# A hybrid decoder layer on eight cores: new places for the small pieces between the FFN groups

## The edit

The table `PLACES` gets new numbers for passes 3 to 17, and partly for the joint pass and for pass 2. No instruction is added or taken away but one wait: loads of tile 2 now wait for the squares of tile 0. The core of the diff (pass 12 and what is left out of the others are redone in the same manner; of pass 16 new numbers are shown, its old ones are those of pass 15):

```diff
--- before
+++ after
 PLACES = {
 ...
     3: {
-        "yr": [.1, 1.1, 2.1, 3.1, 4.1, 5.1, 6.1, 7.1], "zst": [2.15, 4.15, 6.15, 8.15], "sq mx": [1.2, 2.2, 3.2, 4.2,
-        5.2, 6.2, 7.2, 8.2], "fin mx": [10.3], "nr mx": [11.3, 12.3, 13.3, 14.3], "hst": [15.3], "lp": [16.4, 17.4,
-        18.4, 19.4], "cv": [17.4, 17.41, 19.4, 19.41, 22.4, 22.41, 24.4, 24.41], "xb": [18.4, 20.4, 23.4, 25.4], "lg":
-        [19.4, 21.4, 24.4, 26.4], "lm": [19.45, 21.45, 24.45, 26.45], "ix": [20.4, 22.4, 25.4, 27.4], "ls": [20.45,
-        22.45, 25.45, 27.45], "hs": [21.4, 23.4, 26.4, 28.4], "yend": [.02], "yn": [.03], "xload": [12.2, 13.2, 14.2,
-        15.2, 16.2, 17.2, 18.2, 19.2], "hg": [22.3], "xcopy": [5.2, 24.2, 28.2], "sq f": [16.5, 17.5, 18.5, 19.5,
-        20.5, 21.5, 22.5, 23.5], "fin f": [25.5], "nr f": [26.5, 27.5, 28.5, 29.5]},
+        "yr": [.01, .86, 1.92, 2.88, 4.05, 4.05, 7.05, 8.1], "zst": [1.31, 2.55, 3.75, 9.75], "sq mx": [1.8, 3.01,
+        4.02, 5.02, 6.03, 7.04, 7.54, 9.05], "fin mx": [9.89], "nr mx": [10.2, 11.94, 12.53, 13.87], "hst": [17.3],
+        "lp": [15.91, 16.98, 17.84, 21.33], "cv": [16.4, 16.41, 19.41, 19.42, 22.65, 22.67, 24.58, 24.77], "xb":
+        [17.6, 20.3, 23.4, 26.6], "lg": [19.5, 21.79, 25.13, 27.71], "lm": [19.85, 22.55, 25.65, 28.25], "ix": [19.2,
+        21.96, 25.97, 27.67], "ls": [21.05, 23.95, 27.05, 29.85], "hs": [22.4, 28.55, 30.9, 30.9], "yend": [.52],
+        "yn": [.41], "xload": [10.1, 10.82, 12.24, 12.24, 13.27, 14.29, 15.32, 16.94], "hg": [7.26], "xcopy": [8.94,
+        22.68, 23.07], "sq f": [15.6, 17.76, 18.92, 20.08, 21.24, 22.5, 23.56, 24.72], "fin f": [25.8], "nr f":
+        [24.94, 27.12, 27.86, 29.56]},
     11: {
-        "yr": [.1, 1.1, 2.1, 3.1, 4.1, 5.1, 6.1, 7.1], "zst": [2.15, 4.15, 6.15, 8.15], "sq mx": [1.2, 2.2, 3.2, 4.2,
-        5.2, 6.2, 7.2, 8.2], "fin mx": [10.3], "nr mx": [11.3, 12.3, 13.3, 14.3], "hst": [15.3], "lp": [16.4, 17.4,
 ...
-        15.2, 16.2, 17.2, 18.2, 19.2], "q": [.4, .4, 1.4, 1.4], "k": [1.4], "v": [2.4], "hl": [2.4], "sc": [3.9, 5.9,
-        7.9, 9.9, 11.9, 13.9, 15.9, 17.9], "ex": [5.45, 7.45, 9.45, 11.45, 13.45, 15.45, 17.45, 19.45], "nm": [6.46,
-        8.46, 10.46, 12.46, 14.46, 16.46, 18.46, 20.46], "tr": [8.47, 10.47, 12.47, 14.47, 16.47, 18.47, 20.47,
-        22.47], "pv": [11.48, 15.48, 19.48, 23.48], "gp": [10.5, 12.5, 14.5, 16.5], "yc": [12.5, 14.5, 16.5, 18.5],
-        "sq ln": [19.55, 19.55, 19.55, 19.55], "fin ln": [20.55], "nr ln": [21.56, 21.56], "sq la": [26.57, 26.57,
 ...
+        "yr": [.01, .01, .01, .01, .01, .01, .77, 2.73], "zst": [1.85, 2.92, 4.49, 8.32], "sq mx": [.03, .13, .95,
+        1.45, 1.45, 1.95, 2.37, 2.95], "fin mx": [7.1], "nr mx": [11.1, 11.91, 13.59, 13.78], "hst": [18.11], "lp":
 ...
+        "sc": [2.87, 3.1, 6.49, 8.75, 11.64, 13.58, 15.52, 17.46], "ex": [3.25, 4.65, 9.05, 11.65, 13.55, 15.65,
+        18.05, 19.65], "nm": [5.26, 5.46, 10.16, 12.76, 14.76, 16.76, 18.76, 20.66], "tr": [6.47, 7.57, 12.47, 14.87,
+        16.47, 18.87, 21.07, 23.97], "pv": [11.18, 16.28, 20.08, 24.28], "gp": [10.3, 10.7, 12.31, 13.85], "yc":
+        [10.2, 14, 16.7, 17.8], "sq ln": [18.85, 19.85, 19.85, 19.85], "fin ln": [20.95], "nr ln": [21.36, 22.82],
+        "sq la": [25.57, 25.57, 26.57, 27.47], "fin la": [30.7], "nr la": [30.9, 30.9], "hg": [11.17], "sq f": [21.36,
 ...
     13: {
-        "yr": [.1, 1.1, 2.1, 3.1, 4.1, 5.1, 6.1, 7.1], "zst": [2.15, 4.15, 6.15, 8.15], "sq mx": [1.2, 2.2, 3.2, 4.2,
 ...
+        "yr": [.01, .01, .01, .01, .01, .15, .31, .62], "zst": [4.45, 4.45, 7.95, 9.05], "sq mx": [2.5, 3.3, 4.1,
+        4.91, 5.7, 5.7, 5.7, 6.5], "fin mx": [6.7], "nr mx": [11.3, 11.84, 12.25, 12.92], "hst": [14.88], "lp": [16.4,
+        17.4, 18.4, 19.3], "cv": [16.4, 16.41, 19.4, 20.41, 22.4, 22.41, 24.4, 24.41], "xb": [17.4, 20.44, 23.58,
 ...
     14: {
-        "yr": [.1, 1.1, 2.1, 3.1, 4.1, 5.1, 6.1, 7.1], "zst": [2.15, 4.15, 6.15, 8.15], "sq mx": [1.2, 2.2, 3.2, 4.2,
 ...
+        "yr": [.11, .11, .22, 1.26, 3.38, 3.75, 4.44, 6.56], "zst": [3.57, 4.76, 8.09, 9.61], "sq mx": [2.96, 3.54,
+        3.55, 3.72, 3.94, 5.36, 5.91, 6.34], "fin mx": [9.6], "nr mx": [10.27, 10.47, 11.66, 12.87], "hst": [30.9],
+        "lp": [13.7, 17.34, 17.4, 20.52], "cv": [17.4, 17.41, 18.35, 19.46, 21.28, 21.29, 22.47, 23.43], "xb": [19.1,
 ...
     15: {
-        "yr": [.1, .1, .1, 1.1, 1.1, 1.1, 2.1, 2.1], "zst": [1.15, 2.15, 2.15, 3.15], "sq mx": [1.2, 1.2, 1.2, 2.2,
-        2.2, 2.2, 3.2, 3.2], "fin mx": [4.3], "nr mx": [4.3, 4.3, 5.3, 5.3], "hst": [5.4], "lp": [6.4, 7.4, 8.4, 9.4],
 ...
-        30.6, 30.6], "fin f": [30.7], "nr f": [30.8, 30.8, 30.8, 30.8]},
+        "yr": [.11, .22, .82, 1.27, 1.37, 1.37, 2.52, 2.52], "zst": [.01, .81, 1.71, 1.81], "sq mx": [.3, .97, 1.41,
+        1.41, 1.41, 2.54, 2.54, 2.54], "fin mx": [4.4], "nr mx": [4.4, 4.85, 5.5, 5.95], "hst": [6.1], "lp": [6.2,
 ...
+        30.1, 30.1, 30.2], "fin f": [30.9], "nr f": [30.9, 30.9, 30.9, 30.9]},
     16: {
 ...
+        "yr": [.01, .01, .01, .4, 1, 1, 2, 2], "zst": [.31, 1.95, 3.95, 4.25], "sq mx": [1.19, 1.3, 1.3, 1.3, 2.3,
+        2.7, 2.7, 3.1], "fin mx": [4.5], "nr mx": [4, 4.2, 4.76, 4.76], "hst": [4.5], "lp": [6.4, 8.19, 9.29, 12.47],
 ...
+        30.9, 30.9, 30.9, 30.9], "fin f": [30.9], "nr f": [30.9, 30.9, 30.9, 30.9]},
     17: {
-        "yr": [.1, 1.1, 2.1, 3.1, 4.1, 5.1, 6.1, 7.1], "zst": [2.15, 4.15, 6.15, 8.15], "yend": [.02], "yn": [.03]},
+        "yr": [1.8, 2.91, 8.44, 10.77, 16.05, 16.11, 18.59, 20.41], "zst": [12.43, 24.05, 25.34, 29.67], "yend":
+        [.01], "yn": [.01]},
 }
 ...
             def xload(t, m):
                 if x_before(t) is not None:
                     sp.wait_ge(*S["hn"]["mx", x_before(t), m])
+                elif t == 2:
+                    sp.wait_ge(*S["osq"]["f", 0, m])
                 if t - 2 >= SAVE0:
                     sp.wait_ge(*S["zst%d%d" % (t % 2, m // 2)][t - 2])
                 sp.dma_start(out=x_of(t)[:, m, :], in_=xs[t][:, NT * m:NT * (m + 1)]).then_inc(*S["xld%d%d" % (t % 2, m)](t))
```

More of the change, by code:

```diff
@@ L41 @@
     0: {
-        "sq f": [.11, .11, .51, .51, .51, .51, .51, .61], "fin f": [.7], "nr f": [.01, .01, .01, .01], "sq f 2":
-        [39.1, 39.91, 40.22, 40.36, 40.79, 43.06, 43.11, 44.48], "fin f 2": [55.4], "nr f 2": [48.67, 55.31, 56.71,
-        57.39], "xload": [.61, .61, 2.34, 4.03, 4.49, 5.43, 8.94, 27.23], "yn": [60.3, 60.7]},
-    2: {
-        "yr 0": [.01, .11, .18, .98, 1.66, 2.4, 3.14, 3.14], "sq mx 0": [.01, .79, .88, 2.01, 2.96, 3.38, 4.05, 4.05],
[7 rows of a table removed]
-        26.85, 30.5], "xload": [15.4, 15.5, 15.5, 18.2, 18.3, 19.22, 20.23, 20.23], "xcopy": [7.1, 17.51, 27.85],
-        "sq f": [15.51, 21.22, 22, 22, 22.53, 22.68, 23.46, 23.99], "fin f": [25.6], "nr f": [27.4, 28.21, 28.5, 29.8]},
@@ L56 @@
-    3: {
-        "yr": [.1, 1.1, 2.1, 3.1, 4.1, 5.1, 6.1, 7.1], "zst": [2.15, 4.15, 6.15, 8.15], "sq mx": [1.2, 2.2, 3.2, 4.2,
[3 rows of a table removed]
-        22.45, 25.45, 27.45], "hs": [21.4, 23.4, 26.4, 28.4], "yend": [.02], "yn": [.03], "xload": [12.2, 13.2, 14.2,
-        15.2, 16.2, 17.2, 18.2, 19.2], "hg": [22.3], "xcopy": [5.2, 24.2, 28.2], "sq f": [16.5, 17.5, 18.5, 19.5,
-        20.5, 21.5, 22.5, 23.5], "fin f": [25.5], "nr f": [26.5, 27.5, 28.5, 29.5]},
-    11: {
-        "yr": [.1, 1.1, 2.1, 3.1, 4.1, 5.1, 6.1, 7.1], "zst": [2.15, 4.15, 6.15, 8.15], "sq mx": [1.2, 2.2, 3.2, 4.2,
[3 rows of a table removed]
-        22.45, 25.45, 27.45], "hs": [21.4, 23.4, 26.4, 28.4], "yend": [.02], "yn": [.03], "xload": [12.2, 13.2, 14.2,
-        15.2, 16.2, 17.2, 18.2, 19.2], "q": [.4, .4, 1.4, 1.4], "k": [1.4], "v": [2.4], "hl": [2.4], "sc": [3.9, 5.9,
[7 rows of a table removed]
-        "yr": [.1, 1.1, 2.1, 3.1, 4.1, 5.1, 6.1, 7.1], "zst": [2.15, 4.15, 6.15, 8.15], "sq mx": [1.2, 2.2, 3.2, 4.2,
[3 rows of a table removed]
-        22.45, 25.45, 27.45], "hs": [21.4, 23.4, 26.4, 28.4], "yend": [.02], "yn": [.03], "q": [.4, .4, 1.4, 1.4],
[9 rows of a table removed]
-        "yr": [.1, 1.1, 2.1, 3.1, 4.1, 5.1, 6.1, 7.1], "zst": [2.15, 4.15, 6.15, 8.15], "sq mx": [1.2, 2.2, 3.2, 4.2,
[3 rows of a table removed]
-        22.45, 25.45, 27.45], "hs": [21.4, 23.4, 26.4, 28.4], "yend": [.02], "yn": [.03], "q": [.4, .4, 1.4, 1.4],
[9 rows of a table removed]
-        "yr": [.1, 1.1, 2.1, 3.1, 4.1, 5.1, 6.1, 7.1], "zst": [2.15, 4.15, 6.15, 8.15], "sq mx": [1.2, 2.2, 3.2, 4.2,
[3 rows of a table removed]
-        22.45, 25.45, 27.45], "hs": [21.4, 23.4, 26.4, 28.4], "yend": [.02], "yn": [.03], "zg": [15.3], "op": [2.59,
-        3.59, 4.59, 5.59, 6.59, 7.59, 8.59, 9.59], "fin o": [10.6], "or": [19.6, 19.6, 20.6, 20.6, 21.6, 21.6, 22.6,
-        22.6], "sq f": [21.5, 21.5, 22.5, 22.5, 23.5, 23.5, 24.5, 24.5], "fin f": [25.5], "nr f": [26.5, 27.5, 28.5,
-        29.5]},
@@ L114 @@
-    15: {
-        "yr": [.1, .1, .1, 1.1, 1.1, 1.1, 2.1, 2.1], "zst": [1.15, 2.15, 2.15, 3.15], "sq mx": [1.2, 1.2, 1.2, 2.2,
[3 rows of a table removed]
```

(37 more changed lines are left out.)

## What the kernel has to compute

```
x = x + 0.5*rms(swiglu(rms(x, g1), w_gu1, w_down1), p1)          # FFN 1: 1024 -> 2816 -> 1024
h = rms(x, g_mix)
proj = h @ w_in                                                   # x_lru, gate, q, k, v
y_lru  = rg_lru(conv4(x_lru)) * gelu(gate)                        # h_t = a_t*h_(t-1) + u_t, 512 channels
y_attn = attention(q, k, v, window 128, sinks)                    # 8 heads, 2 kv heads, head_dim 64
y = concat(rms(y_lru), rms(y_attn)) @ w_o
x = x + rms(y, p_mix)
x = x + 0.5*rms(swiglu(rms(x, g2), w_gu2, w_down2), p2)          # FFN 2, as FFN 1
# x: (2, 8192, 1024) float32
```

## Baseline

| what | value |
|---|---|
| median of three executions | 3132.46 us (2843.84 to 3207.57) |
| the profiled execution | 2840.81 us, span 2839.3 us, granted clock 0.966 on the core shown |
| TensorE (PE) busy | 2610.8 us, 92% of the span |
| VectorE (DVE) busy | 1549.3 us, 55% |
| ScalarE (ACT) busy | 1482.8 us, 52% |
| chain that ended last | PE 77%, ACT 8%, DVE 7%, issue 5%, DMA 3% |
| PE idle, 0 to 80 us | 22.3 us |
| PE idle, 80 to 600 us | 10.7 us |
| PE idle, 600 to 1500 us | 20.1 us |
| PE idle, 1500 to 2300 us | 74.0 us |
| PE idle, 2300 us to the end | 101.3 us |

### Profiler output for the unedited kernel

One profiled execution on the slowest core, in us unless ns is written; L12 is line 12 of the kernel. 1 busy time (PEld: TensorE's weight loads), 2 busy tenths in 40 slices (PEclk: granted clock), 3 DMA queues, 4 the chain that ended last, 5 costly groups with the idle time before them and its releaser, 6 DMA issues.

```text
span 2839.3 us, 41737 instructions; the slowest of 8 cores (2818.4 to 2839.3 us)
## 1 busy us (share of the span) xinstructions
PE 2610.8 (92%) x12120; PEld 1162.7 (41%) x12120; DVE 1549.3 (55%) x2468; ACT 1482.8 (52%) x2444; POOL 213.3 (8%) x262
## 2 busy tenths in 40 slices
PE   6999999999999999999999899898898888787897
PEld 2444444444444444444444344344343333233343
DVE  3322866556555556564648556656646564456352
ACT  3123583746455554647366856746745465446521
POOL 1110000000000000000000000011222212000000
PEclk9999999999999999999999999999999989898998
DMA  9876466666685867687876555455365743463343
GB/s 210 165 150 140 141 180 185 163 183 173 182 192 171 200 175 197 177 226 192 245 196 182 164 172 167 127 179 162 100 212 168 234 127 113 134 207 99 113 157 111
DMA packets 178971, 480.50 MB, mean 169 GB/s; under 512 B 27904, under 2 KB 36224, under 8 KB 175808
## 3 DMA queue, kind: packets, MB, share of 16 engines
q1 hardware_dynamic: 136800, 356.67, 39.9%
q0 software_dynamic: 41952, 121.16, 21.0%
HBM read 454.72 MB, written 93.06 MB: 193 GB/s over the span
## 4 chain that ended last, share of the span: by engine, by line
PE 77%; ACT 8%; DVE 7%; issue 5%; DMA 3%; DVEq 0%; ACTq 0%; SPq 0%; POOL 0%; POOLq 0%
PE ps L595 23%; PE ps L565 21%; PE ps L571 20%; PE ps L551 8%; PE ps L611 2%; PE ps L583 1%; DVE s_sg L958 1%; DMA s_ring<-bgu 1%; ACT s_sqn L787 1%; ACT L844 1%; ACT L733 1%; PE ps L626 1%; DMA s_ring<-bwin 1%; DMA s_ring<-bgu,s_table 1%; DVE s_y L972 1%
## 5 line engine op out<-in xcount | busy, mean ns | idle before, releaser
L565 PE MATMUL ps<-s_hnf,s_ring 128*128 128x512 bf16 x3168 | 776.8, 388 | 36.6 <-DVE s_hnf L1012 10.7
L571 PE MATMUL ps<-s_hnf,s_ring 128*128 128x512 bf16 x3168 | 756.0, 382 | 0.0
L595 PE MATMUL ps<-s_act,s_ring 128*128 128x512 bf16 x2992 | 688.1, 387 | 14.4 <-DVE s_act L964 14.4
L958 DVE SCALAR_TENSOR_TENSOR s_sg<-s_sg,ps 128x512 f32<-128x512 f32 x396 | 271.4, 685 | 616.2 <-ACT s_sg L733 610.6
L733 ACT ACTIVATE s_sg<-ps 128x512 f32<-128x512 f32 x396 | 235.6, 595 | 490.4 <-PE ps L565 482.8
L565 PEld LDWEIGHTS ps<-s_hnf,s_ring 128*128 128x128 bf16 x3168 | 310.1, 99 | 433.3 <-issue 88.2
L571 PEld LDWEIGHTS ps<-s_hnf,s_ring 128*128 128x128 bf16 x3168 | 312.4, 99 | 381.8 <-issue 15.2
L595 PEld LDWEIGHTS ps<-s_act,s_ring 128*128 128x128 bf16 x2992 | 295.3, 99 | 383.9 <-issue 50.6
L964 DVE TENSOR_TENSOR s_act<-ps,s_sg 128x512 bf16<-128x512 f32 x374 | 258.6, 692 | 85.0 <-PE ps L571 63.0
L742 ACT ACTIVATE s_y<-ps 128x512 f32<-128x512 f32 x136 | 80.5, 592 | 255.8 <-PE ps L595 248.8
L551 PE MATMUL ps<-s_hnm,s_ring 128*128 128x512 bf16 x832 | 199.2, 386 | 14.3 <-DVE s_hnm L1012 8.6
(11 more groups left out here) (163 smaller groups left out, 2289.7 us busy)
## 6 DMA issues: line engine op xcount, KB each, us to landing
s_ring<-bgu SPq DMA_DIRECT2D x286, 512.0 KB
s_ring<-bd SPq DMA_DIRECT2D x208, 352.0 KB
s_ring<-bwin SPq DMA_DIRECT2D x114, 256.0 KB
s_X<-xs SPq DMA_DIRECT2D x96, 256.0 KB, 4.1
z_save<-s_X SPq DMA_DIRECT2D x32, 512.0 KB, 6.0
s_ring<-wgu POOLq DMA_DIRECT2D x22, 512.0 KB
bgu<-s_ring SPq DMA_DIRECT2D x22, 512.0 KB, 7.6
bgu<-wgu POOLq DMA_DIRECT2D x22, 512.0 KB
```

The lines of the kernel that those rows point to most:

```text
L565: ins = pe.matmul(bg[:], lhsT=w[:, kk * 256:kk * 256 + 128], rhs=hnf[s % 2][:, kk, :], start=(kk == 0), stop=(kk == 7))
L571: ins = pe.matmul(bu[:], lhsT=w[:, kk * 256 + 128:kk * 256 + 256], rhs=hnf[s % 2][:, kk, :], start=(kk == 0), stop=(kk == 7))
L595: ins = pe.matmul(bank[:], lhsT=w[:, kk % HJ * 128:(kk % HJ + 1) * 128], rhs=act_of(s, kk), start=(kk == 0), stop=(kk == NJ - 1))
L958: ve.scalar_tensor_tensor(out=sg[n][:], in0=sg[n][:], scalar=1.0, in1=ps[2 * n][:], op0=ALU.add, op1=ALU.mult).then_inc(*S["gmul"](s, j))
```

## Measured

The edit saved 5.1% of the run time.

The changed kernel takes 2699.5 us (median of 2697.46, 2699.15, 2699.88 and 2702.12 us) against 2843.84 and 2845.24 us before: a ratio of 0.9491, 95% interval 0.9468 to 0.9514. The medians over all executions, 2700.64 against 2988.85 us, hold executions in which one die ran at a lower clock, and are not compared. The profiled execution took 2697.46 us.

A forecast was written before the change was run, and what follows sets the result against it. TensorE was taken to bound the kernel; gains of 10 us (passes 3 to 10), 25 (11 to 14), 30 (last three) and 15 (clock), less 15 for bursts, made 65 us net: 2844 to 2780 us, between 2720 and 2850.

The forecast's parts named there:

- TensorE bounds the kernel, and only its idle time and clock can be won: Whole kernel: TensorE is busy 2610.8 of 2839.3 us with all matmuls kept, so only idle time and its clock can be won.
- Passes 3 to 10 give 10 us: Passes 3 to 10, where groups follow almost without a gap: 10 of about 20 us of TensorE idle time go.
- Passes 11 to 14 give 25 of 74 us idle: Passes 11 to 14: new distances between pieces and their readers win 25 of 74 us of TensorE idle time.
- The last three passes give 30 of 101 us, as the chains at their ends stay: Last three passes: 30 of 101 idle us go; norms at the ends of passes 15 and 16 stay a serial chain.
- The clock gives 15 us: Late part of the kernel: granted clock rises from about 0.90 to 0.93 over 438 busy us, giving 15 us.
- Bursts of residual adds at the start of a pass cost 15 us: Starts of passes 11, 13 and partly 14, 16: adds on VectorE stall TensorE 3 to 5 us each, 15 us.

## Review

### Why the prediction was right in its direction and wrong in its size

The forecast was 2780 us, between 2720 and 2850 us; the kernel takes 2699.5 us, 5.1% less than before, and lies under the range. The main cause is that TensorE idles 98.4 us less (130.1 instead of 228.5 us), because pieces that it waits for on ScalarE, the squares of the norms and the convolution's copies above all, now stand further ahead of the matmuls that read them. Its matmuls take 45.0 us less as well, because the granted clock rose with it, from 0.966 to 0.983. Half of the gain, 71.8 us, lies in passes 11 to 14, where the waits for the squares of the norms alone fell from 28.6 to 2.1 us. Put back one at a time, the places of passes 3 to 10 cost about 23 us, those of passes 11 to 14 57 us, those of passes 15 and 16 45 us.

- *TensorE bounds the kernel, and only its idle time and clock can be won.* Right: the same 12120 matmuls, and VectorE and ScalarE nearly as busy as before (1545.5 and 1464.0 us instead of 1549.3 and 1482.8).
- *Passes 3 to 10 give 10 us.* Too small: they gave 21.5 us. The convolution's copy came 2.1 us too late in each of the eight passes (17.0 us in all), and its new place took that away whole. Idle time fell by less, from 20.2 to 6.2 us, because five waits for weights stand there now (4.9 us). The clock, 0.99 before and 1.00 after, gave the other 7.5 us.
- *Passes 11 to 14 give 25 of 74 us idle.* The step that failed most. It took a third of the idle time as the share that new distances can win, without a reason for the share. (The 74 us were counted from 1500 to 2300 us; 65.8 us lie in the four passes.) Idle time fell from 65.8 to 17.4 us, 48.4 us or nearly three quarters. With nothing but the norms' sums and the scalings behind them moved 0.9 of a place in the old kernel, 27 us were won at once (2815.9 us). It weighed the single waits only from 2300 us on, and left out the largest of this stretch, 28.6 us in ten waits for squares.
- *The last three passes give 30 of 101 us, as the chains at their ends stay.* The mechanism was right: at the ends of passes 15 and 16 TensorE still waits 21.1 us in 16 waits for the norms' squares, as before, and pass 17 is 0.3 us longer. Idle time in passes 15 and 16 fell by 37.3 us (92.1 to 54.9), in front of gates, scores and projections ahead of these ends.
- *The clock gives 15 us.* It gave 45.0, and this is the second term that failed. The term was taken for the end of the kernel alone, and there it was right: the matmuls of passes 15 and 16 take 14.6 us less. Those of passes 11 to 14 take 23.4 us less and those of passes 3 to 10 7.5 us less, which the sum put at nothing. The granted clock shows it: in passes 11 to 14 0.96 over 748.8 us before (30 us lost) against 0.99 over 677.0 us (7 us lost). Over the whole kernel about half a microsecond of clock came back with each microsecond of idle time that went (45.0 for 98.4).
- *Bursts of residual adds at the start of a pass cost 15 us.* Wrong for the kernel as a whole: they added 0.7 us of waits. With the adds of passes 11 and 13 and the norm that reads them spread again, the kernel became no faster (0.9523 of before instead of 0.9491). VectorE is tied up for 10.6 us in pass 11, but TensorE has only one gate and up group to hand over in this time. The rest is query and key projections, which need nothing of VectorE, and the only idle time is 0.51 us, for weights. The prediction had compared the burst with the gate groups alone and had not looked at what else stands there, nor at the old order. Its mechanism is real where gate groups do stand alone: in pass 16 TensorE waits 2.7 us behind four adds in a row. But the old order had bursts of three adds in passes 15 and 16 and waited 3.4 us in each, so both passes went from 6.8 to 7.5 us of such waits only.

So two terms, passes 11 to 14 and the clock outside the last passes, hold 23 and 31 of the 80 us by which the forecast was too high, and the bursts some 15 us. The sizes inside the sum had no measured price behind them; that the last passes came out near their 45 us (30 idle, 15 clock; measured 51.5) is partly luck.

What is not settled: which single places make the gain of passes 15 and 16. With only the recurrence's pieces put back 29 us were lost, with only the attention's 17 us, and taking the longest wait out of the old kernel by one swap gained 2 to 4 us. So the places of both families matter. Whether they matter by how they stand to each other is not shown, since the two losses add up to what all places of these passes cost (45 us), and no smaller set was found. The three groups' returns add up to some 13 us less than the gain. In passes 11 to 14 weight loads keep TensorE waiting 4.5 us and not 11.9 us once the passes around them are new, which may be part of it; the rest is within the intervals.

### What to carry to other kernels

Where one engine bounds the kernel and others feed it in program order, read its waits pass by pass and over the whole span, and count the clock with each wait: here a microsecond of idle time was worth about one and a half. A wait that was taken out by moving one kind of piece came back by half in one case (28.6 us went, 13.9 us came up elsewhere) and in full in another (12.2 us went, 13.5 us came up). So look at the next piece that stands too near before counting the gain; all pieces of passes 11 to 14 placed anew won 48.4 us of idle time, where moving one kind of reader won 18.5 us. And a burst on a helper engine is to be judged by what the bounding engine has to do meanwhile that does not need the helper, and by the bursts that the old order had already.

### What the runs showed of the hardware

The granted clock fell behind waits as short as 2.1 us. In pass 3 of the kernel before, TensorE idled 2.09 us for the convolution's copy and was busy before and after. The timeline of TensorE there, and the stretches up to that wait's end, behind it, and after (columns: from:to, length, then busy us and instructions of PE, PEld, DVE, ACT and POOL, granted clock, DMA share and GB/s):

```profile
501.21 1.89 PE L571 MATMUL ps<-s_hnf,s_ring 128*128 128x512 bf16 x8
505.19 0.84 PE L626 MATMUL ps<-s_xcb,s_wgb 128*128 128x512 bf16 x2 [2.09 <-ACT s_xcb L819]
505.82 6.39 PE L595 MATMUL ps<-s_act,s_ring 128*128 128x512 bf16 x22
```

```profile
495.00:505.40 10.40, 8.31 (x39) 3.66 (x38) 3.51 (x7) 9.19 (x14) 1.04 (x2) 1.00 0.64 157
505.40:508.80 3.40, 3.40 (x9) 1.17 (x8) 3.19 (x5) 0.54 (x2) 0.00 (x0) 0.50 0.56 183
508.80:520.00 11.20, 11.20 (x53) 5.08 (x52) 9.57 (x17) 9.45 (x15) 0.00 (x0) 1.00 0.47 129
```

The clock fell from 2.4 to 1.2 GHz (0.50) for 3.4 us, with matmuls running all through them, 9 instead of some 16. The same followed five of the eight waits of passes 3 to 10. What it costs is seen by pass: TensorE is busy 129.61 us in pass 3, with such a stretch, and 128.15 us in pass 4, without one, so the wait of 2.1 us cost 1.5 us more. The three passes without a stretch are hardly shorter all the same (131.3 to 131.6 us against 131.7 and 131.8), since TensorE waits a second time in each of them, 1.06 us in front of a down group. With the copy's new place, the clock of the profiled core stayed at 1.00 through all eight passes, and a pass without a wait takes 128.1 us.

Over the whole run the clock times the span gives a loss of 96.5 us before (0.034 of 2839.3) and 45.8 us after (0.017 of 2695.9). The difference is 50.7 us, beside the 45.0 us by which TensorE's busy time fell. The Trainium skill, "TensorE: Matmul & The Clock Gate", Terms, puts the penalty at the throttled time multiplied by (1 - K/N), half of it at the lower level. By it 3.4 us at 0.50 cost 1.7 us, and the trace agrees nearly: the difference of the two passes is 1.5 us.
